# Last norm's parameters as two rows, spread by TensorE in expert 30, with one shift product at the end

## The edit

The gain and shift of the last norm were broadcast over 128 partitions by two transfers of 512 KB. Now they come as two rows of 4 KB, issued behind the gain row of the first norm in expert 18. In expert 30 (NE - 2) TensorE spreads each row over 128 partitions by a product with a row of ones, the gain after the transposes of the hidden layer and the shift after the down product, each in two halves into banks 7 and 5; ScalarE copies the banks to `lnbc`. Bank 7 keeps the first half of the shift until the end; the second half in bank 5 is made again there. Three identity products stand at the end in place of five. VectorE makes the diagonal and tile 1's variance term, which GpSimd made before.

```diff
+        ln2_row = cut(3072, 2, D, parts=1)
...
# SyncE, in the loads of expert 18
                         sp.dma_start(gain, ln1_g).then_inc(ln1_in, 16)
+                        sp.dma_start(ln2_row[:, 0, :], ln2_g).then_inc(ln2_in, 16)
+                        sp.dma_start(ln2_row[:, 1, :], ln2_b).then_inc(ln2_in, 16)
...
             experts(ROUNDS - 1, "late")
-            sp.wait_ge(u_ps, NE - UNROLL + 1)
-            sp.dma_start(lnbc[:, 0, :], ln2_g.broadcast_to([P, D])).then_inc(ln2_in, 16)
-            sp.dma_start(lnbc[:, 1, :], ln2_b.broadcast_to([P, D])).then_inc(ln2_in, 16)
...
# GpSimd
-            link(root(rstd[:, 0:1], vtmp[:, 0:1], P))
-            nc.gpsimd.tensor_scalar(diag[:, :], ident[:, :], rstd[:, 0:1], None, ALU.mult).then_inc(diag_ok, 1)
-            pool.wait_ge(ssq, 3)
-            link(nc.gpsimd.tensor_scalar(vtmp[:, 1:2], sso[:, 4:5], 1.0 / D, LN_EPS, ALU.mult, ALU.add))
-            root(rstd[:, 1:2], vtmp[:, 1:2], P).then_inc(rstd2, 1)
+            for t in range(NT):
+                pool.wait_ge(var2, t + 1)
+                root(rstd[:, t:t + 1], vtmp[:, t:t + 1], P).then_inc(rstd2, 1)
...
# ScalarE, in tile(30), after the copy of hidT
+                if norm_rows:
+                    for r in range(2):
+                        act.wait_ge(ln2_row_ps, r + 4)
+                        for h, b in enumerate((bank[7], bank[5])):
+                            ins = nc.scalar.activation(lnbc[:, r, h * 512:(h + 1) * 512], b[:, :], ACT.Copy)
+                        ins.then_inc(ln2_row_ok, 1)
...
# TensorE
+            def norm_row(r, h):
+                return mm(bank[(7, 5)[h]][:, :], ones[0:1, :], ln2_row[0:1, r, h * 512:(h + 1) * 512], start=True, stop=True)
...
# in tile(31), ahead of the up product
+                    pe.wait_ge(ln2_row_ok, 6)
                 hidden(1, bank[5], u_ok, u_ps)
...
                 ins.then_inc(hidT_ps, 1)
+                if isinstance(n, int) and n == NE - 2:
+                    pe.wait_ge(ln2_in, 32)
+                    for h in range(2):
+                        ins = norm_row(0, h)
+                    ins.then_inc(ln2_row_ps, 1)
...
# after the down product
+                if isinstance(n, int) and n == NE - 2:
+                    pe.wait_ge(ln2_row_ok, 5)
+                    for h in range(2):
+                        ins = norm_row(1, h)
+                    ins.then_inc(ln2_row_ps, 1)
...
# at the end
-            pe.wait_ge(ln2_in, 32)
-            for h in range(2):
-                mm(bank[4 + h][:, :], ones[0:1, :], lnbc[0:1, 1, h * 512:(h + 1) * 512], start=True, stop=False)
-            keep_clock(bank[7], 5)
+            norm_row(1, 1)
+            keep_clock(bank[6], 3)
             pe.wait_ge(diag_ok, 1)
             for h in range(2):
                 pe.wait_ge(cen, 2 * NT + h + 1)
-                mm(bank[4 + h][:, :], diag[:, :], z2[:, 0, h * 512:(h + 1) * 512], start=False, stop=True).then_inc(fin_ps, 1)
+                mm(bank[(7, 5)[h]][:, :], diag[:, :], z2[:, 0, h * 512:(h + 1) * 512], start=False, stop=True,
+                   skip_group_check=True).then_inc(fin_ps, 1)
...
# VectorE
-            dve.wait_ge(ln2_in, 32)
+            dve.wait_ge(ln2_row_ok, 6)
...
-            for h in range(2):
-                centred(0, h, mv[:, 0, 0:1], ALU.subtract).then_inc(cen, 1)
+            centred(0, 0, mv[:, 0, 0:1], ALU.subtract).then_inc(cen, 1)
+            dve.wait_ge(rstd2, 1)
+            ts(diag[:, :], ident[:, :], rstd[:, 0:1], None, ALU.mult).then_inc(diag_ok, 1)
+            centred(0, 1, mv[:, 0, 0:1], ALU.subtract).then_inc(cen, 1)
...
             for h in range(2):
                 ins = centred(1, h, nmean[:, 0:1], ALU.add)
             link(ins)
-            dve.wait_ge(rstd2, 1)
+            dve.wait_ge(ssq, 3)
+            ts(vtmp[:, 1:2], sso[:, 4:5], 1.0 / D, LN_EPS, ALU.mult, ALU.add).then_inc(var2, 1)
+            dve.wait_ge(rstd2, 2)
```

More of the change, by code:

```diff
@@ L268, in build @@
         diag_ok, fin_ps, fin0 = sem("diag_ok"), sem("fin_ps"), sem("fin0")
+        ln2_row_ps, ln2_row_ok = row_ps, h1T_ok
         def linker(eng, s):
@@ L752, in xT_evac, with tile @@
                 ins.then_inc(xT_ok, 1)
-            def tile(n, par, first, second, ahead, tail):
+            def tile(n, par, first, second, ahead, tail, norm_rows=False):
                 act.wait_ge(a_ok, n + 1)
@@ L778, in _ @@
             for k in range(UNROLL):
-                tile(NE - UNROLL + k, k % 2, False, False, 1 - k // 2 if k < UNROLL - 2 else None, False)
+                tile(NE - UNROLL + k, k % 2, False, False, 1 - k // 2 if k < UNROLL - 2 else None, False,
+                     k == UNROLL - 2)
             act.wait_ge(list_ok, 1)
@@ L804, in _ @@
                 act.wait_ge(fin_ps, h + 1)
-                nc.scalar.activation(z2[:, 0, h * 512:(h + 1) * 512], bank[4 + h][:, :], ACT.Copy).then_inc(fin0, 1)
+                nc.scalar.activation(z2[:, 0, h * 512:(h + 1) * 512], bank[(7, 5)[h]][:, :], ACT.Copy).then_inc(fin0, 1)
             act.wait_ge(fin0, 2)
@@ L1349, in _ @@
                         scatter(i + NE, t, 0)
-            pe.wait_ge(ln2_in, 32)
-            for h in range(2):
-                mm(bank[4 + h][:, :], ones[0:1, :], lnbc[0:1, 1, h * 512:(h + 1) * 512], start=True, stop=False)
-            keep_clock(bank[7], 5)
+                norm_row(1, 0)
+            norm_row(1, 1)
+            keep_clock(bank[6], 3)
             pe.wait_ge(diag_ok, 1)
```

## The computation

```python
def expert_block(inp):
    tok, gt, e = inp
    xb = t_pad[tok]
    hid = clamped_swiglu(xb @ w_gate[e] + b_gate[e], xb @ w_up[e] + b_up[e])
    yb = hid @ w_down[e] + b_down[e]
    return (yb * gt[:, None].astype(yb.dtype)).astype(t.dtype)
...
ff = moe_ffn(h.reshape(-1, D_MODEL), router_w[l], ...)
h = layer_norm(DEEPNORM_ALPHA * h + ff, ln2_g[l], ln2_b[l])   # (t - mu) * rsqrt(var + eps) * g + b
...
return h[:, N_META:]
```

## The kernel as it stood

| what | value |
|---|---|
| median of 3 runs | 1059.69 us (1058.49 to 1059.8) |
| profiled execution, its own time | 1057.99 us |
| span of its trace | 1056.2 us |
| TensorE (PE) busy | 1019.8 us, 97% |
| VectorE (DVE) / ScalarE (ACT) / GpSimd (POOL) busy | 228.7 / 143.8 / 30.6 us |
| read from HBM | 424.59 MB, 403 GB/s over the span |
| last 13 us: PE / DVE / ACT / POOL busy | 6.97 / 6.40 / 4.57 / 1.93 us |

### Profiler output for the unedited kernel

One profiled execution on the slowest core, in us unless ns is written; L12 is line 12 of the kernel. 1 busy time (PEld: TensorE's weight loads), 2 busy tenths in 40 slices (PEclk: granted clock), 3 DMA queues, 4 the chain that ended last, 5 costly groups with the idle time before them and its releaser, 6 DMA issues.

```text
span 1056.2 us, 12142 instructions
## 1 busy us (share of the span) xinstructions
PE 1019.8 (97%) x5116; PEld 448.6 (42%) x5116; DVE 228.7 (22%) x495; ACT 143.8 (14%) x348; POOL 30.6 (3%) x50
## 2 busy tenths in 40 slices
PE   8999999999999999999999999999999999999997
PEld 7888764333333333332333333333333333233332
DVE  5453652111111111111111112211111111111112
ACT  3312331111111111101110011111111111011102
POOL 1230100000000000000000000000000000000000
PEclk9999999999999999999999999999999999999999
DMA  9894889999999999999999999999999999999995
GB/s 314 274 412 191 267 314 357 432 426 436 431 429 430 433 432 431 431 434 432 431 431 434 431 429 430 431 433 430 431 428 434 432 432 429 434 426 426 428 419 238
DMA packets 40587, 426.21 MB, mean 404 GB/s; under 512 B 6986, under 2 KB 19411, under 8 KB 24036
## 3 DMA queue, kind: packets, MB, share of 16 engines
q1 hardware_dynamic: 38516, 424.12, 95.9%
q10 hardware_dynamic: 2032, 1.53, 0.6%
HBM read 424.59 MB, written 1.05 MB: 403 GB/s over the span
## 4 chain that ended last, share of the span: by engine, by line
PE 69%; DMA 29%; ACT 1%; DVE 0%; issue 0%; SPq 0%; POOL 0%; DVEq 0%; POOLq 0%; ACTq 0%
PE bank L1215 29%; DMA ring<-in_moe_w_up 18%; PE bank L1266 15%; DMA ring<-in_moe_w_gate 11%; PE bank L1195 4%; PE bank L1187 4%; PE bank L871 3%; PE bank L886 2%; PE bank L1061 2%; PE bank L1049 1%; PE bank L1003 1%; PE bank L1257 1%; PE bank L1135 1%; PE bank L964 1%; PE bank L1069 1%; PE bank L1235 1%
## 5 line engine op out<-in xcount | busy, mean ns | idle before, releaser
L1215 PE MATMUL bank<-ring,arena 128*64 128x512 f32 x1980 | 444.5, 601 | 24.5 <-DMA ring<-in_moe_w_up 20.7
L1215 PEld LDWEIGHTS bank<-ring,arena 128*64 128x64 f32 x1980 | 141.3, 138 | 297.3 <-issue 253.6
L1266 PE MATMUL bank<-ring,arena 128*64 128x512 f32 x1024 | 226.8, 595 | 1.5 <-issue 1.5
L1266 PEld LDWEIGHTS bank<-ring,arena 128*64 128x64 f32 x1024 | 71.5, 137 | 151.7 <-issue 150.1
L1663 DVE COPY arena<-bank 128x512 f32<-128x512 f32 x32 | 22.1, 692 | 326.1 <-PE bank L1266 326.1
L756 ACT ACTIVATE arena<-arena 128x512 f32<-128x512 f32 x32 | 20.1, 630 | 451.4 <-DVE arena L1650 451.4
L1195 PE MATMUL bank<-arena 64*128 64x512 f32 x256 | 72.0, 640 | 0.9 <-DVE arena L1663 0.9
L1187 PEld LDWEIGHTS bank<-arena 128*128 128x128 f32 x480 | 58.8, 196 | 22.8 <-issue 22.8
L1657 DVE TENSOR_SCALAR arena<-bank 128x512 f32<-128x512 f32 x32 | 22.1, 692 | 209.2 <-PE bank L1215 209.2
L767 ACT ACTIVATE arena<-bank 128x512 f32<-128x512 f32 x32 | 19.1, 597 | 336.3 <-PE bank L1257 336.3
L1187 PE MATMUL bank<-arena 128*128 128x128 f32 x480 | 64.5, 288 | 0.0
(11 more groups left out here) (281 smaller groups left out, 514.6 us busy)
## 6 DMA issues: line engine op xcount, KB each, us to landing
ring<-in_moe_w_down SPq DMA_DIRECT2D x25, 4096.0 KB, 28.3
ring<-in_moe_w_gate SPq DMA_DIRECT2D x24, 4096.0 KB, 24.7
ring<-in_moe_w_up SPq DMA_DIRECT2D x24, 4096.0 KB, 27.5
ring<-in_moe_w_down SPq DMA_DIRECT2D x10, 2048.0 KB, 16.6
ring<-in_moe_w_gate SPq DMA_DIRECT2D x9, 2048.0 KB, 21.4
ring<-in_moe_w_up SPq DMA_DIRECT2D x9, 2048.0 KB, 15.1
ring<-in_w_in SPq DMA_DIRECT2D x12, 1024.0 KB, 11.9
ring<-in_moe_w_gate SPq DMA_DIRECT2D x8, 1024.0 KB, 17.9
```

Of the source, the lines that this page charges most:

```text
L1215: ins = mm(b[h * SL:(h + 1) * SL, :], (xA[pp], xB)[q][:, k, par * SL:(par + 1) * SL], columns(unit_at(m, kt), h), start=False, stop=kt == ...
L1266: ins = mm(bank[6][h * SL:(h + 1) * SL, :], hidT[:, kt % 4, (kt // 4) * SL:(kt // 4 + 1) * SL], unit_at(2, kt)[:, h * 512:(h + 1) * 512], ...
```

## A guess before measuring

Weights pace TensorE up to expert 31's last up unit, then TensorE's own order, the scatter and the last norm set the time; 1059.7 + 2.6 (products less waits) + 0.3 (norm) - 0.1 (crowding) = 1062.5 us, range 1060.6 to 1064.2.

## Timing with the edit

Run time stayed within half a per cent, up by 0.41%.

The changed kernel takes 1062.83 us (median of 11 runs, 1060.97 to 1065.99) against 1058.72 us before (11 runs, 1057.8 to 1059.8). The ratio is 1.0041, 95% interval 1.0031 to 1.0051; the medians differ by 4.11 us. The profiled execution took 1062.54 us, with a span of 1060.5 us (before: 1057.99 and 1056.2).

What follows compares the result with a forecast made beforehand.

Steps and rivals of the forecast that it cites:

- That work added to TensorE in expert 30 reaches the end, but for what later waits take: Experts 30 and 31: added TensorE work is free only as far as it fills later waits for weights; about 2.6 us left.
- The products, 3.4 us for four: Expert 30, TensorE: four added row products at 0.86 us each, 3.4 us for four, delaying no weight transfer.
- The clock: TensorE's clock: the prediction names no change of it and gives it no term in its sum.
- The waits that swallow, 0.8 us: Last gate and up units: waits of 0.31 and 0.31 us, and 3.85 against 3.65 us, can swallow together 0.8 us.
- The last norm, 0.3 us later: Tail, tile 1: the diagonal joins VectorE's four products, the variance term waits behind them; last products 0.3 us later.
- The 0.1 us that the forecast gave back for less crowding: Tail: tile 0 leaves earlier, though its writes did not end last; less crowding may give back 0.1 us.
- The rival, products that overlap with their neighbours at half the price: Expert 30: row products overlap and cost half, 1.7 us, less 0.8 us of waits: 1060.8 us; chance of same time 0.23.
- That the two removed broadcasts were worth nothing: Transfer queue: the two broadcasts stand behind the last weights, off the critical path, so removing them gains nothing.

## Looking back

### Why the forecast was right in its direction and short in its size

The kernel became 0.41% slower (interval 0.31 to 0.51%), 1062.8 against 1058.7 us, because TensorE got four row products (each spreads half a row over 128 partitions) in expert 30, behind that expert's waits for weights, and because its granted clock fell to 0.50 (1.2 GHz) during the first pair of them. In the trace that is 3.9 us for the products and 1.6 us for the clock, of which the waits of expert 31 took back 1.24 us. With only the new order of the last norm the kernel took 1058.82 us, as before; with only the spreading in expert 30 it took 1062.69 us, as with the whole change.

The forecast was 1062.5 us, from 1059.7: 2.8 us more, where the medians differ by 4.11 us. That the time came out within 0.3 us is partly luck: 1059.7 was the median of three runs, 1.0 us above that of eleven, and made up for most of what the sum lacked. Point by point:

- **That work added to TensorE in expert 30 reaches the end, but for what later waits take.** Right. The stretch from the last wait for weights in expert 30 to the last scatter grew from 42.08 to 46.35 us, by 4.27 us.
- **The products, 3.4 us for four.** Near. With the products made over all 128 partitions in place of one (zeros in the other 127), at the full clock, the path from that wait to the start of expert 31 grew by 3.72 us (17.61 for 13.89 us; the pairs took 1.81 and 1.91 us). With one row it was about 0.2 us more, without the clock's part: the first pair began 0.09 us later behind the transposes, and the scatter 0.10 us later behind the pair. The Trainium skill says in "TensorE: Matmul & The Clock Gate", Part 3: Packing small matmuls — row/col tiling, that a product with few rows leaves most of the array idle. How much of the array is idle stands in no trace; the times fit in that nothing was saved by using one row: the second pair took 1.91 us with one row and with 128.
- **The clock.** Missed; this is the step that failed. The sum took every later product at the length it had before, and so put a fall of the clock at nothing, without a reason. During the first pair the granted clock fell to 0.50 of 2.4 GHz, from about 1010.7 to 1014 us; the pair itself took 0.17 us more than at the full clock, the scatter behind it 2.00 us and not 1.06 us, and the down product 0.49 us more than in the kernel with 128 rows: 1.6 us. With the products over 128 rows the clock stayed at 1.00, the stretch was 1.78 us shorter (the 1.6 us and the 0.2 us above) and the kernel took 1060.76 us. What made the clock fall is less sure than what it cost: it fell there in both traced kernels that have a one-row pair in that place, and not in the one with 128 rows, but in other stretches it fell in some rounds of the same work and not in others. The Trainium skill says in "TensorE: Matmul & The Clock Gate", Part 1: The HAM clock gate, that the gate follows how busy the array has been lately, with two states, half and full. The two levels agree with the trace; but here the profile shows the engine busy without a gap for over 2 us when the clock fell (1008.30 to 1010.7 us), so that PE shows as busy does not say that the clock holds.
- **The waits that swallow, 0.8 us.** Short: 1.24 us were swallowed in expert 31. The forecast added up three gaps (0.31, 0.31 and 0.2 us) that the timeline prints against modelled ends; from start to start there was more. The mechanism is shown by place: with the two products that spread the gain moved ahead of expert 30's gate and up products, whose waits are longer, the kernel took 1059.33 us, 0.06% over before (interval -0.03 to 0.15%), though there the clock did not fall either.
- **The last norm, 0.3 us later.** Right in kind: 0.21 us by the trace (6.74 for 6.53 us from the last scatter to VectorE's last products), and 6.54 us with only the diagonal and the variance term back on GpSimd. Too small to be seen in the times. The 0.1 us that the forecast gave back for less crowding can't be read from these traces.
- **The rival, products that overlap with their neighbours at half the price.** It did not happen: a pair cost 1.81 to 1.91 us even at the full clock.

In the trace the parts close: 3.72 us for the products, 0.19 us for their joints with one row, 1.60 us for the clock, less 1.24 us of waits, is 4.27 us. The forecast had 3.4 - 0.8 = 2.6 us for this stretch. The 0.44 us of waits that it didn't count were less than the clock that it didn't count.

That the two removed broadcasts were worth nothing was not tried by itself. They stood in the queue behind the last weights, and the kernel with only the new end, which kept them, took as long as the kernel before.

### What to carry to other kernels

Work that is moved from another place onto an engine is free only where that engine still waits later. Where a stream of weights paces TensorE, put such products ahead of a long wait for weights and not behind it (1059.3 against 1062.8 us here; somewhat over half of that is the pair, the rest the clock, which did not fall in the traced run). A product that spreads one row took as long as one over 128 rows here, and the work behind it can run at half the clock; where such a product can't be kept off the path, it is worth trying to fill the other rows with zeros (1060.8 against 1062.8 us). When a trace shows untouched instructions at twice their length, look at the granted clock first.

### What the runs showed of the hardware that was not expected

One-row products did not always lower the clock. It fell to 0.50 during or right behind the first pair in the profiles of the changed kernel and of the one with the spreading alone, where the pair comes after waits of 0.5 and 1.2 us for weights and of 0.5 us for VectorE, and a few short transposes. It stayed at 1.00 behind the second pair, which follows 7.5 us of down products or more, and behind both pairs in the kernel with the gain's pair moved to the start of expert 30. It fell once more in the kernel with only the end of the change, behind its pair of shift products (at 1048.10) and the identity products:

```profile
1051.00:1052.00 1.00, 1.00 (x2) 0.43 (x2) 1.00 (x2) 0.64 (x3) 0.00 (x0) 0.50 0.00 0
```

There it was 0.50 from about 1050.8 to 1054.2 us, and the last two products took 3.58 us, 1.98 us in the changed kernel; that execution took 1059.8 us, the longest of its eleven, and the median is unmoved. In the kernel before, the same pair at the end, behind the same scatter but with five identity products after it in place of three, left the clock at 1.00.

The clock also fell where no one-row product was near, and the same work did not always make it fall. In every traced kernel, the one before among them, it went to 0.50 four or five times between 400 and 925 us, each time in the up products behind a wait of 1.9 us for their weights. In the kernel before it fell behind four of seven such waits. Two of the seven, the first with the clock at 1.00 throughout, the second with the fall:

```profile
826.86 7.09 PE L1215 MATMUL bank<-ring,arena 128*64 128x512 f32 x32 [1.91 <-DMA ring<-in_moe_w_up]
...
856.00 8.78 PE L1215 MATMUL bank<-ring,arena 128*64 128x512 f32 x32 [1.92 <-DMA ring<-in_moe_w_up]
```

So here one trace with a fall, or without one, does not say what a kernel does in every run. What decides it is open. The runs of the changed kernel also spread more (1060.97 to 1065.99 us) than those with 128 rows (1060.05 to 1062.15 us); whether the clock falls in every run of the one and in none of the other, and whether further falls make that spread, is open.
